# Toeplitz tiles of a depthwise convolution loaded from GpSimd, behind the root of a later v tile

**Trace summary.** How to read it: one execution, slowest core, us unless ns; L and a number is a source line. 1 busy time by engine, 2 the same in 40 slices (tenths; PEclk the granted TensorE clock), 3 DMA queues, 4 the chain that set the end, 5 groups by cost and what they waited for, 6 DMA issues and landing times.

```text
span 1016.5 us, 18137 instructions; the slowest of 8 cores (1010.6 to 1016.5 us)
## 1 busy us (share of the span) xinstructions
PE 973.7 (96%) x5944; PEld 481.4 (47%) x5944; DVE 550.7 (54%) x1052; ACT 418.6 (41%) x722; POOL 91.5 (9%) x157
## 2 busy tenths in 40 slices
PE   0699999999999999989999999999999999999997
PEld 0444444444445555545555554444444444444443
DVE  4653445444336766656676756665453735437244
ACT  2452443444325636454535442255244252442512
POOL 1000101101100000000001000010110101111000
PEclk9889999999999999999999999999999999999999
DMA  8995597787677878687858864356656445482342
GB/s 272 330 315 164 202 252 179 223 249 194 179 196 238 257 247 236 209 275 193 289 160 256 245 176 141 89 155 220 191 172 217 125 165 173 143 262 85 124 142 108
DMA packets 125241, 204.52 MB, mean 201 GB/s; under 512 B 82333, under 2 KB 90525, under 8 KB 117199
## 3 DMA queue, kind: packets, MB, share of 16 engines
q1 hardware_dynamic: 120399, 186.32, 58.4%
q0 software_dynamic: 2304, 8.39, 5.3%
q10 hardware_dynamic: 2448, 8.65, 2.3%
HBM read 160.99 MB, written 50.74 MB: 208 GB/s over the span
## 4 chain that ended last, share of the span: by engine, by line
PE 93%; DMA 3%; SPq 1%; DVE 1%; issue 1%; ACT 0%; POOL 0%; POOLq 0%; DVEq 0%; ACTq 0%
PE ps L789 32%; PE ps L840 22%; PE ps L754 20%; PE ps L890 10%; PE ps L781 2%; PE ps L735 2%; DMA sb_ada<-w_mod 2%; PE ps L816 1%; PE ps L798 1%; PE ps L722 1%; DMA sb_T<-taps_scratch 1%; SPq L451 1%; PE ps L769 1%; DVE sb_accq L1136 0%; ACT sb_hT L940 0%
## 5 line engine op out<-in xcount | busy, mean ns | idle before, releaser
L789 PE MATMUL ps<-sb_hT,sb_wb 128*128 128x512 bf16 x1024 | 239.1, 379 | 0.4 <-ACT sb_vhat L1079 0.2
L754 PE MATMUL ps<-sb_wa,sb_hT 128*128 128x512 bf16 x960 | 210.0, 379 | 0.9 <-ACT sb_hT L940 0.9
L754 PEld LDWEIGHTS ps<-sb_wa,sb_hT 128*128 128x128 bf16 x960 | 93.3, 98 | 112.2 <-issue 3.0
L789 PEld LDWEIGHTS ps<-sb_hT,sb_wb 128*128 128x128 bf16 x1024 | 93.5, 97 | 95.9 <-issue 0.5
L840 PE MATMUL ps<-sb_wout,sb_ybt 128*128 128x512 bf16 (+1 forms) x520 | 121.1, 376 | 0.0
L840 PE MATMUL ps<-sb_wout,sb_sga 128*128 128x512 bf16 (+1 forms) x520 | 121.1, 376 | 0.0
L890 PE MATMUL ps<-sb_wb,sb_hT 128*128 128x512 bf16 x512 | 114.7, 379 | 0.0
L789 PE MATMUL ps<-sb_hT,sb_wg 128*128 128x512 bf16 x512 | 111.8, 379 | 0.0
L1211 DVE SCALAR_TENSOR_TENSOR sb_Gt<-sb_th,ps 128x512 bf16<-128x512 bf16 x64 | 43.6, 686 | 111.4 <-PE ps L754 110.3
L1090 ACT ACTIVATE sb_sgb<-ps 128x512 bf16<-128x512 f32 x64 | 38.2, 596 | 137.3 <-PE ps L789 137.3
L978 ACT ACTIVATE sb_Gp<-sb_Gw 128x336 bf16<-128x336 bf16 x128 | 94.1, 775 | 0.0
(11 more groups left out here) (88 smaller groups left out, 885.9 us busy)
## 6 DMA issues: line engine op xcount, KB each, us to landing
sb_T<-taps_scratch SPq DMA_DIRECT2D x32, 1024.0 KB, 9.3
sb_xt<-x SPq DMA_DIRECT2D x32, 512.0 KB, 9.1
sb_hT<-hT_scratch SPq DMA_DIRECT2D x16, 1024.0 KB, 9.8
sb_xres<-x SPq DMA_DIRECT2D x32, 512.0 KB, 5.1
out<-sb_xres SPq DMA_DIRECT2D x31, 512.0 KB, 3.5
sb_Gw<-glu_scratch SPq DMA_DIRECT2D x8, 1344.0 KB, 13.7
conv_scratch<-sb_Gw SPq DMA_DIRECT2D x8, 1029.0 KB
sb_ada<-w_first SPq DMA_DIRECT2D x16, 512.0 KB, 17.4
```

Of the source, the lines that this page charges most:

```text
L754: mm = pe.matmul(ps[:, b, :], lhsT=hT[:, (t // 4) % 2, j, (t % 4) * 128:(t % 4) * 128 + 128], rhs=wa[:, s, j, 512 * u:512 * u + 512], star ...
L789: mm = pe.matmul(ps[:, b, :], lhsT=w[:, j, c * 128:(c + 1) * 128], rhs=hT[:, n % 2, j, :], start=(j == 0), stop=(j == KD - 1))
```

**Old kernel.**

| what | before |
|---|---|
| median time | 1017.44 us |
| profiled execution, time and span | 1018.02 us, span 1016.5 us |
| TensorE (PE) busy | 973.7 us, 96% |
| DVE, ACT, POOL busy | 550.7, 418.6, 91.5 us |
| TensorE in the chain that ended last | 93% |
| TensorE waiting for a Toeplitz tile (core 4) | 3.4 us, once |
| loads of Toeplitz tiles | 32 of 1024 KB, 9.3 us to landing (median) |

**Computes.**

```python
h = RMSNorm(x) * (1 + scale(c)) + shift(c)            # x: 4096 x 1024 for each sequence
a, a_glu, a_gate, u, v, b_gate = split(h @ W_in, 6)   # 1024 columns each
y_a = silu(layer_norm(depthwise_conv31(a * sigmoid(a_glu)) + conv_b)) * silu(a_gate)
y_b = u * (W_s @ layer_norm(v) + b_s) * silu(b_gate)  # W_s: 8 heads, over chunks of 128 positions
x = x + gate(c) * (concat(y_a, y_b) @ W_out)
return RMSNorm(x)
```

**Change tried.** GpSimd issues all 32 loads. The first three go out together, once unit NU-5 of the first stage is in PSUM. A load whose slot comes free behind v tile q of a block (q = 0, 1, 2) is issued after the root of v tile q+1 of that block; those of the last v tile and of the u columns follow in order after the last root. The wait for the group that frees the slot is kept.

```diff
-            def load_T(m):
-                if m >= NTS:
-                    sp.wait_ge(*filled(("cv", GPU * (m - NTS + 1) - 1)))
-                sp.dma_start(out=T[:, m % NTS, :, :],
-                             in_=bass.AP(R_d, m * TU * 128, [[1, 128], [1, TU * 128]])).then_inc(ld_T[m % NTS], 16)
...
-                if n in (60, 62):
...
-                    load_T((n - 60) // 2)
 
             load_Gw(0)
-            load_T(2)
...
             def conv_dmas(slot):
                 for k in conv_at[slot]:
                     ch = k // GPC
-                    if k % GPU == GPU - 1 and k // GPU + NTS < NTU:
-                        load_T(k // GPU + NTS)
...
+            def load_T(m):
+                if m >= NTS:
+                    po.wait_ge(*filled(("cv", GPU * (m - NTS + 1) - 1)))
+                po.dma_start(out=T[:, m % NTS, :, :],
+                             in_=bass.AP(R_d, m * TU * 128, [[1, 128], [1, TU * 128]])).then_inc(ld_T[m % NTS], 16)
+
+            def next_T(slot):
+                for k in conv_at[slot]:
+                    if k % GPU == GPU - 1 and k // GPU + NTS < NTU:
+                        load_T(k // GPU + NTS)
...
+            po.wait_ge(st_taps, 16)
+            po.wait_ge(st_zero[0], 16)
+            po.wait_ge(st_zero[1], 16)
+            po.wait_ge(s_bm, 8)
+            po.wait_ge(s_wsT, 1)
+            po.wait_ge(s_gmat, 2)
+            po.wait_ge(*filled(("z", NU - 5), 0))
+            for m in range(3):
+                load_T(m)
             for i in range(NB):
-                for t in range(4 * i, 4 * i + 4):
+                for q in range(4):
+                    t = 4 * i + q
                     if 22 <= t < 30 and t % 2 == 0:
                         cast(wg, 2, ld_wg, t - 22, t - 20)
                     v_rstd(t)
+                    if q:
+                        next_T(("v", i, q - 1))
+                next_T(("v", i, 3))
+                for c in range(8):
+                    next_T(("u", i, c))
```

**Forecast.** The prediction took TensorE as the limit in the blocks the change touches. It added waits of 4.2, 0.3 and about 0.5 us, or 5 us, for 1022 us, with a range of 1015 to 1031 us.

**Outcome.** The kernel now needs 1.0% more time.

The changed kernel took 1027.17 us (median of 5 runs, 1026.38 to 1029.25) against 1017.62 us for the kernel before: a ratio of 1.0100, with a 95% interval of 1.0084 to 1.0116. It is slower by 1%. Ratios leave disturbed runs out, so they can differ a little from the quotient of two medians.

The account below looks back on a forecast made before the run.

Parts of the forecast that it names:

- TensorE sets the pace: In the eight projection blocks with convolution TensorE is the limit; a tile matters only if it lands after TensorE needs it.
- The load of block 2 would leave 5.9 us later: Waiting for the second v tile's root, ending at 391.4 us, delays the load by 5.9 us from SyncE's 385.46.
- 5.8 us left before its need: In block 2, the time from the load's leaving to the group that needs it, at 397.20 us: 5.8 us.
- a new wait of about 4.2 us: In block 2, with a tile landing of 10 us, TensorE stands for about 4.2 us.
- GpSimd's issues, 0.57 us each, stay off the path: The issue itself and the roots behind it stay off the path, since roots are 4 us apart.
- The direction, slower by less than 2%: Whole kernel: 1022 us forecast, with a chance of 0.95 for a time within 2%.
- the sum of 5 us: Whole kernel: added waits of 4.2, 0.3 and about 0.5 us, or 5 us, giving 1022 us.
- 0.3 for block 3: Block after block 2: a new wait of 3.7 us against the old 3.4, counted as 0.3 us.
- 0.5 for the other blocks: Later blocks: 0 to 1 us for a late-freed slot, 0 to 1 more behind GpSimd's weight load; about 0.5 summed.
- Block 6: Later block whose slot comes free late in the first tile: almost 10 us of slack, TensorE stands 0 to 1 us.
- a new wait of 3.7 us against the old one of 3.4: Block 3: root done near 438.8 us, tile landed at 448.8, need at 445.1, so TensorE waits 3.7 us.

**Why the prediction missed.**

**Main cause.** GpSimd issues a tile of taps only behind the reciprocal root of the next v tile, and on its own queue the tile no longer stands ahead of SyncE's loads. In block 2 (blocks of 512 positions, counted from 0) the tile therefore leaves 9.8 us after the block begins instead of 3.9 and lands 10.5 us later in the median, while TensorE comes to it after about 15.7 us. TensorE then stands for 3.7 to 6.1 us, and its granted clock over the block is 0.94 to 0.97, where it was 1.00.

Two things are needed for this. With GpSimd still issuing, but ahead of that root, the waits fell to at most 1.3 us and the ratio to the kernel before from 1.0100 to 1.0036. The other 0.36% comes with the queue: there a load of windows on SyncE's queue, overtaken by three tiles, took 26.2 to 27.4 us instead of 13.1 to 17.3, and held up ScalarE and TensorE behind it. With the root's delay left in but SyncE issuing, the ratio was 1.0031. Neither half alone makes 1.0100. The delay uses up the slack, and a longer landing then falls on TensorE in full: it waited 4.6 us for the tile in the median, and 1.7 us with the same delay in SyncE's queue, where the landing took 7.5 us.

Why the landing is longer is argued, not shown. GpSimd's queue is not slow by itself: in block 3, with an equally late issue, a tile landed in 7.1 us from GpSimd and in 7.2 us from SyncE. In block 2 SyncE's windows and weights were under way beside it, and no run took them away.

**What the prediction had right.** TensorE sets the pace. The load of block 2 would leave 5.9 us later (it did), with 5.8 us left before its need. A landing of 10 us would make a new wait of about 4.2 us; the median of eight cores was 4.6 us, with a landing of 10.5 us. GpSimd's issues, 0.57 us each, stay off the path: TensorE's waits for normalized v were 0.2 us on core 4 before and after. The direction, slower by less than 2%, was right.

**What failed: the sum of 5 us.** The prediction added 4.2 us for block 2, 0.3 for block 3 and 0.5 for the other blocks. The spans of core 4, the one read for it, differ by 9.3 us, and the median times by 9.55. Three terms were mis-sized.

- *The price of a wait.* The prediction counted the wait alone. In the stretch behind it TensorE ran at 0.50 of its clock, the 1.2 GHz level: on core 4, 16 products took 6.01 us instead of 3.61. Block 2 grew by 8.6 us there, of which 6.1 is the wait. The rest, 2.5 us on core 4 and 1.5 to 2.8 us on the eight cores, was left out. With the wait filled by 16 products that nobody uses, the clock stayed at 1.00 in that block on every core and the block was 2.3 us shorter in the median, about 0.3 of it from an earlier landing. The kernel as a whole gained nothing by it (1026.58 us), as later blocks were longer, so the term is shown for the block and not in the time.
- *The core that counts.* A landing of 10 us is the median's; the two slowest cores have 11.8 and 12.0 us and waits of 6.0 and 6.1 us, 1.8 and 1.9 us over the predicted term.
- *Block 6.* The prediction gave 0 to 1 us for the block in which the slot comes free late in the first tile. There the tile landed in 11.0 to 12.7 us and TensorE stood for 1.5 to 3.1 us; the block grew by 2.8 us on core 4, where 0.5 us had been allowed for all such blocks together.

The terms as measured: on core 4, 8.6 us in block 2, 0.3 in block 3 and 2.8 in block 6 make 11.7 us, less a first stage that ended 2.6 us sooner on core 4, or 9.1 of the 9.3 us. The 2.6 us are no effect of the change (the median of eight cores stayed at 285 us), so the sum was off by more than the spans show. Block 3, where the prediction set a new wait of 3.7 us against the old one of 3.4, came out as forecast, 0.3 us, by luck: the wait was 2.0 us and not 3.7, as the tile landed in 8.1 us, and the slow clock made up the rest. (TensorE's arrival there, put at 445.1 us, is at 444.8 us in the trace of before, and the root ends at 438.6 us and not 438.8; the two nearly cancel.)

**What was never at stake.** Taking the loads out of SyncE's order did relieve block 3, where the load of hidden rows had held the tile up. Holding SyncE back to its old waits, with the tiles still on GpSimd, made the kernel slower still (1.0171; TensorE's wait for the tile in block 3 went from 1.0 to 4.5 us in the median), so the freed order of SyncE was a gain inside the loss, and not its cause.

**What to carry to other kernels.**

Work out the slack of a prefetch for the one slot where it is least, and put nothing in front of it there: here a delay of 5.9 us, before a landing that had 11.7 us in all, lengthened a block of 47.2 us by 6.6 us in the median. Price a stall of the busiest engine with the slow stretch behind it, on the slowest core, and not with its own length on the median core. Before a load moves to another engine's queue, look at what it stood ahead of: it loses that place, and slows what it used to share a queue with.

**What the runs showed of the hardware.**

- Two queues share the transfers rather than take turns by age. With the tiles on GpSimd's queue, issued ahead of the roots, a load of windows on SyncE's queue took 27.4 us on one core, and three tiles that left after it landed before it, the first in 9.7 us; in one queue, before the change, such a load took 14.1 us behind a tile. The Trainium skill, "DMA: Bandwidth & Descriptors", section "Queues, rings and completion order", says that each DMA engine goes round the queue rows that have work, packet by packet; the trace agrees in that both queues moved data in the same 19 us, 3.15 MB and 1.29 MB.
- For the same 1 MB tile, issued equally late, SyncE's queue landed in 7.5 us and GpSimd's in 10.5 us in block 2, and in 7.2 and 7.1 us in block 3 (medians of eight cores). In block 2 other loads had left SyncE's queue ahead of GpSimd's tile, so the difference is not shown to be the queue's own.
- TensorE's clock did not fall behind every wait. Before the change, core 4 stood for 3.4 us and kept 1.00 over block 3, while core 1 stood for 2.6 us and had 0.97. In the changed kernel core 4 had 0.97 over block 3 with a wait of 2.0 us, and 1.00 over block 6 with one of 3.1 us. Which waits cost the clock is left open.
